# A hybrid encoder block: the recurrent branch's first projection inside the attention loop, head sums in four column groups

### Which function is being tuned?

```python
q, k, v, xr, yr, g_attn, g_lru = jnp.split(h @ w_in, IN_SPLITS, axis=-1)
q = apply_rope(rms_norm(q.reshape(b, s, N_ATTN_HEADS, HEAD_DIM), q_norm_w), positions)   # k likewise
...
o, lse = dilated_window_attention(...)          # 3 groups of 4 heads: (window, dilation) = (128,1), (512,4), (2048,16)
attn = jnp.sum(grp_w[..., None] * jnp.stack(outs), axis=0)      # weights from the softmax denominators
...
xc = lax.conv_general_dilated(xr, conv_w, ...) + conv_b         # depthwise, width 4
a_f, u_f = rglru_coeffs(xc, lru_w_a[0], ...); a_b, u_b = rglru_coeffs(xc, lru_w_a[1], ...)
lru = (h_fwd + h_bwd) * jax.nn.gelu(yr)                         # forward and backward linear scans
merged = sigmoid(g_attn) * (attn @ w_attn_branch) + sigmoid(g_lru) * (lru @ w_lru_branch)
```

### What does the change do?

1. The head sums of squares are made by four quarters of the tokens (256 each) in four column groups, all in one PSUM bank. The square root is one instruction on 128x256; the reciprocal is four of 32x256, which put the quarters back side by side.
2. The x and y projections of recurrent channel 0 (96 matmuls) are issued inside the attention loop, behind the scores of each step, by a table: 10, 8, then 5 to 8 matmuls a step. They collect in PSUM banks that the loop gives up for it (the values' two banks become one); ACT copies the four halves to SBUF (`leave`). The splits of their weights move ahead: the first to the end of the front stage.
3. Behind the loop PE now projects x of channel 1 and the first half of the tokens of its y. The convolution and the GELU of channel 0 read SBUF.
4. In the recurrence's first pass PE has no x projection left and half of the y projection. Some semaphores of that stage are merged.

The core of the diff:

```diff
@@ stage_front: ACT, DVE, PE
-            for h in range(2):
-                nc.scalar.activation(rstd[:, halves[h]], ps_s[ROWS * h:ROWS * (h + 1), h, :], ACT.Sqrt,
-                                     bias=const[0:ROWS, C_EPS:C_EPS + 1]).then_inc(std_ready, 1)
+            nc.scalar.activation(head_std, ps_s[:, 0, 0:quarter], ACT.Sqrt,
+                                 bias=const[:, C_EPS:C_EPS + 1]).then_inc(std_ready, 1)
...
             for i in range(2):
                 b.split_high(act, "vv", 2, i)
+            b.split_high(act, "xy", 0, 0)
             for t in range(4):
                 act.wait_ge(v_ps, V0_TILES + 4 + t + 1)
...
-            nc.vector.reciprocal(rstd[:, :], rstd[:, :]).then_inc(inverted, 1)
+            for n in range(4):
+                nc.vector.reciprocal(rstd[:, n * quarter:(n + 1) * quarter],
+                                     head_std[ROWS * n:ROWS * (n + 1), :]).then_inc(inverted, 1)
...
+            b.split_low(dve, "xy", 0, 0)
             dve.wait_ge(g.acc_free, 24)
...
-                for h in range(2):
-                    last = nc.tensor.matmul(ps_s[ROWS * h:ROWS * (h + 1), h, :], const[:, at:at + ROWS], square[:, halves[h]],
+                for n in range(4):
+                    last = nc.tensor.matmul(ps_s[ROWS * n:ROWS * (n + 1), 0, 0:quarter], const[:, at:at + ROWS],
+                                            square[:, n * quarter:(n + 1) * quarter],
                                             start=(j == 0), stop=(j == n_qk - 1))
@@ stage_attention
-    SCORED, JOIN_AT, SPLIT_AT = 3, TT, (5, 11)
+    SCORED, JOIN_AT = 3, TT
+    SPLIT_AT = {5: (0, 1), 19: (1, 0)}
+    FILL = [10, 8, 5, 5, 5, 5, 5, 5, 6, 6, 6, 6, 0, 8, 8, 8]
+    HALF_FILL = 3 * KC
+    LEAVE_AT = {14: 0, 15: 1, 23: 2}
...
+    values_out = ps_o[:, 0, 0:2 * P]
+    fill_bank = lambda part: ps_e if part == 1 else ps_o[:, 1, :]
...
-                if k >= 2:
-                    pe.wait_ge(o_read, k - 1)
+                if k:
+                    pe.wait_ge(o_read, k)
...
+            def fill(first, count):
+                for i in range(first, first + count):
+                    part, at = divmod(i, HALF_FILL)
+                    k = b.items[("xy", 0)] + part // 2
+                    if at == 0:
+                        pe.wait_ge(b.split_ready, k + 1)
+                        if part >= 2:
+                            pe.wait_ge(fill_out, (1, 3)[part - 2])
+                    c, m = divmod(at, 3)
+                    whi, wlo = (b.shaped(r, "xy", k % 2) for r in (b.hi, b.lo))
+                    w, a = ((whi, g.h_hi), (whi, g.h_lo), (wlo, g.h_hi))[m]
+                    last = nc.tensor.matmul(fill_bank(part), w[:, c, :], a[:, c, part % 2 * HALF:(part % 2 + 1) * HALF],
+                                            start=(at == 0), stop=(at == HALF_FILL - 1))
...
                 if k < len(steps):
                     scores(k)
+                    fill(sum(FILL[:k]), FILL[k])
...
-            b.project(ps_x, "xy", 0, 0, g.h_hi, g.h_lo, (0,))
+            b.project(ps_x, "xy", 1, 0, g.h_hi, g.h_lo, (0,))
             join_out(1)
-            b.project(ps_x, "xy", 0, 0, g.h_hi, g.h_lo, (1,))
+            b.project(ps_x, "xy", 1, 0, g.h_hi, g.h_lo, (1,))
             join_back(1)
-            b.project(ps_y, "xy", 0, 1, g.h_hi, g.h_lo, (0,))
+            b.project(ps_y, "xy", 1, 1, g.h_hi, g.h_lo, (0,))
             for n in range(4):
                 join_spread(1, n)
-            b.project(ps_y, "xy", 0, 1, g.h_hi, g.h_lo, (1,))
...
+            def leave(part):
+                act.wait_ge(fill_done, part + 1)
+                if part == 0:
+                    act.wait_ge(s_ps, 3 * TT)
+                nc.scalar.activation(fill_place(part), fill_bank(part), ACT.Copy).then_inc(fill_out, 1)
...
             join_out(1)
+            dve.wait_ge(fill_out, 2)
+            conv(b, g, dve, chain, 0, g.area[:, 6 * T:7 * T])
             join_gap(1)
+            b.split_low(dve, "xy", 1, 1)
             join_back(1)
             join_scale(1)
-            conv(b, g, dve, chain, 0, ps_x)
-            b.split_low(dve, "xy", 1, 0)
@@ stage_lru, PE
-                b.project(flat(ps_x), kind, n, 0, g.h_hi, g.h_lo)
+                if j:
+                    b.project(flat(ps_x), kind, n, 0, g.h_hi, g.h_lo)
...
                 gates(j, F, "gates_f")
-                pe.wait_ge(sem["gelu_done"], j + 1)
-                if j + 1 < KC:
+                if j:
+                    pe.wait_ge(sem["gelu_done"], j + 1)
+                if j == 0:
+                    b.project(flat(ps_y), kind, n, 1, g.h_hi, g.h_lo, (1,))
+                elif j + 1 < KC:
                     b.project(flat(ps_y), kind, n, 1, g.h_hi, g.h_lo)
```

More of the change, by code:

```diff
@@ L432, in stage_front @@
         pos = pos.bitcast(I32)
+        head_std = g.attn_t[:, 1, 0:quarter]
         xt_six, xt_two = spare[:, 0:6, :], g.k_rest[:, 0:2, :]
@@ L942, in stage_attention @@
         const = g.const
+        values_out = ps_o[:, 0, 0:2 * P]
+        fill_bank = lambda part: ps_e if part == 1 else ps_o[:, 1, :]
+        fill_place = lambda part: g.area[:, (6, 4)[part // 2] * T + part % 2 * HALF:(6, 4)[part // 2] * T + (part % 2 + 1) * HALF]
         flat_t = ps_t[:, :, :].rearrange("p a n -> p (a n)")
@@ L1013, in values @@
                         at = 0 if n < 2 else P
-                        last = nc.tensor.matmul(ps_o[HD * s:HD * (s + 1), k % 2, at:at + P], v[first:end, heads[s]],
+                        last = nc.tensor.matmul(values_out[HD * s:HD * (s + 1), at:at + P], v[first:end, heads[s]],
                                                 prob_t[(2 * k + s) % 4][first:end, n * P:(n + 1) * P],
@@ L1017, in values @@
                 last.then_inc(pv_done, 1)
+            def fill(first, count):
[11 more added lines that the diff above has]
+                                            start=(at == 0), stop=(at == HALF_FILL - 1))
+                    if at == HALF_FILL - 1:
+                        last.then_inc(fill_done, 1)
+                        if part % 2:
+                            pe.wait_ge(fill_done, part + 1)
+                            pe.sem_inc(b.pair_done, 1)
             def join_out(h):
@@ L1023, in join_out @@
                     pe.wait_ge(mixed, 4)
+                else:
+                    pe.wait_ge(fill_out, 2)
                 nc.tensor.matmul(ps_e[:, 0:WINDOW], to0, wide[:, 0, :], start=True, stop=True).then_inc(made, 1)
@@ L1097, in _ @@
                 if u in SPLIT_AT:
-                    b.split_high(act, "xy", 0, SPLIT_AT.index(u))
+                    b.split_high(act, "xy", *SPLIT_AT[u])
+                if u in LEAVE_AT:
+                    leave(LEAVE_AT[u])
                 if u == 2 * (JOIN_AT + 2):
@@ L1101, in _ @@
             evacuate(n_units - 1)
+            leave(3)
+            b.split_high(act, "xy", 1, 1)
             join_gap(1)
-            b.split_high(act, "xy", 1, 0)
         @block.vector
@@ L1331, in direction @@
                                           bias=c4[:, k:k + 1]))
-                nc.scalar.activation(root[:, way, :], recur[:, way, :], ACT.Tanh, scale=c2n[:, k:k + 1],
-                                     bias=c2n[:, k:k + 1]).then_inc(sem["half_tanh"], 1)
-                act.wait_ge(sem["half_tanh"], 2 * j + way + 1)
+                link(nc.scalar.activation(root[:, way, :], recur[:, way, :], ACT.Tanh, scale=c2n[:, k:k + 1],
+                                          bias=c2n[:, k:k + 1]))
             link(nc.scalar.activation(small[:, 0, :], par[:, B_LAM:B_LAM + 16], ACT.Abs))
@@ L1382, in before_root, with after_root @@
                                                in1=xc[:, j % 2, :], op0=ALU.add, op1=ALU.mult).then_inc(sem["ix"], 1)
-            def after_root(j, way, w, u):
+            def after_root(j, way):
                 dve.wait_ge(sem["sqrt"], 2 * j + way + 1)
                 nc.vector.scalar_tensor_tensor(out=root[:, way, :], in0=decay[:, way, :], scalar=1.0,
-                                               in1=root[:, way, :], op0=ALU.add, op1=ALU.mult).then_inc(sem[w], 1)
-                dve.wait_ge(sem[w], j + 1)
+                                               in1=root[:, way, :], op0=ALU.add, op1=ALU.mult).then_inc(sem["weighted"], 1)
+                dve.wait_ge(sem["weighted"], 2 * j + way + 1)
                 dve.wait_ge(sem["ix"], 2 * j + way + 1)
                 nc.vector.scalar_tensor_tensor(out=inp[:, way, :], in0=inp[:, way, :], scalar=0.5,
-                                               in1=root[:, way, :], op0=ALU.mult, op1=ALU.mult).then_inc(sem[u], 1)
-                dve.wait_ge(sem[u], j + 1)
+                                               in1=root[:, way, :], op0=ALU.mult, op1=ALU.mult).then_inc(sem["driven"], 1)
+                dve.wait_ge(sem["driven"], 2 * j + way + 1)
             e, s, s2, q = (small[:, n, :] for n in range(4))
```

21 lines of the change are left out of this document (11 added, 10 removed).

### What does the profiler show before the change?

The page is one execution under the profiler, slowest core; times in us unless marked ns, Lnnn a source line. Parts: engine busy times, 40 slices in busy tenths (PEclk is TensorE's granted clock), DMA queues, the critical chain, the costliest instruction groups (busy, mean ns, idle before and its releaser), DMA issues.

```text
span 2105.1 us, 26382 instructions
## 1 busy us (share of the span) xinstructions
PE 2049.2 (97%) x10199; PEld 1667.9 (79%) x10199; DVE 1603.8 (76%) x1584; ACT 1217.8 (58%) x1133; POOL 189.5 (9%) x145
## 2 busy tenths in 40 slices
PE   6999989999999999998999999999999999999998
PEld 4777977777778888887778888888888888888886
DVE  5776757588865533555999889889888889989985
ACT  4522256377754322434667777777777777777774
POOL 3000000111000000002621011101110011101100
PEclk8999999999999999999999999999999999999999
DMA  8666120322112211237899999999999999999994
GB/s 278 180 181 172 58 61 2 93 64 71 54 66 96 70 50 57 85 126 264 312 357 394 388 389 385 386 394 389 388 383 392 383 389 380 378 395 389 381 379 156
DMA packets 247390, 516.32 MB, mean 245 GB/s; under 512 B 8300, under 2 KB 65048, under 8 KB 247320
## 3 DMA queue, kind: packets, MB, share of 16 engines
q1 hardware_dynamic: 236688, 484.84, 62.8%
q0 software_dynamic: 8032, 24.12, 4.5%
q10 hardware_dynamic: 2600, 6.38, 1.3%
HBM read 487.53 MB, written 16.78 MB: 240 GB/s over the span
## 4 chain that ended last, share of the span: by engine, by line
PE 62%; DVE 2%; POOL 1%; DMA 1%; issue 0%; ACT 0%; POOLq 0%; DVEq 0%; ACTq 0%
PE ps_gu L2510 31%; PE ps_down L2510 16%; PE ps_projected L307 5%; PE ps_projected L2091 4%; PE ps_turn L2505 2%; POOL h_lo L2469 1%; PE ps_branch L1725 1%; DVE h_lo L2328 1%; DVE third_split L2328 1%; PE ps_projected L1750 1%; DMA lru_t<-in_const 0%; PE ps_branch L2053 0%; DMA attn_t<-h_rows,slot_token 0%; PE ps_branch L2034 0%; PE ps_branch L2065 0%
## 5 line engine op out<-in xcount | busy, mean ns | idle before, releaser
L2328 DVE TENSOR_TENSOR h_lo<-tiles,h_hi 128x2048 fp32r<-128x2048 f32 x247 | 554.6, 2286 | 62.9 <-ACT h_hi L2283 61.4
L2283 ACT ACTIVATE h_hi<-tiles 128x2048 fp32r<-128x2048 f32 x252 | 468.8, 1911 | 80.1 <-PE ps_down L2510 42.7
L2328 DVE TENSOR_TENSOR third_split<-tiles,third_split 128x2048 fp32r<-128x2048 f32 x126 | 282.9, 2287 | 38.9 <-ACT third_split L2283 36.0
L2283 ACT ACTIVATE third_split<-tiles 128x2048 fp32r<-128x2048 f32 x128 | 238.1, 1911 | 41.1 <-PE ps_down L2510 24.9
L2510 PE MATMUL ps_gu<-h_hi,moe_x_hi 128*128 128x512 f32 x640 | 251.0, 392 | 3.1 <-POOL h_lo L2469 1.5
L2510 PE MATMUL ps_gu<-h_hi,moe_x_lo 128*128 128x512 f32 x640 | 249.4, 390 | 0.0
L2510 PE MATMUL ps_gu<-h_lo,moe_x_hi 128*128 128x512 f32 x640 | 249.0, 389 | 0.0
L2510 PE MATMUL ps_gu<-third_split,moe_x_hi 128*128 128x512 f32 x768 | 239.7, 393 | 0.0
L307 PE MATMUL ps_projected<-h_hi,hi_ring 128*128 128x512 f32 x480 | 189.1, 394 | 1.7 <-DVE lo_ring L294 0.9
L307 PE MATMUL ps_projected<-h_lo,hi_ring 128*128 128x512 f32 x480 | 187.0, 390 | 0.0
L307 PE MATMUL ps_projected<-h_hi,lo_ring 128*128 128x512 f32 x480 | 186.8, 389 | 0.0
(11 more groups left out here) (380 smaller groups left out, 3770.3 us busy)
## 6 DMA issues: line engine op xcount, KB each, us to landing
tiles<-in_w_gate SPq DMA_DIRECT2D x64, 2048.0 KB, 11.3
tiles<-in_w_up SPq DMA_DIRECT2D x64, 2048.0 KB, 11.8
tiles<-in_w_down SPq DMA_DIRECT2D x64, 2048.0 KB, 11.6
tiles<-in_w_ada SPq DMA_DIRECT2D x24, 1024.0 KB, 8.4
tiles<-in_w_in SPq DMA_DIRECT2D x17, 1024.0 KB, 5.5
tiles<-in_w_in SPq DMA_DIRECT2D x16, 512.0 KB, 6.4
tiles<-in_w_lru_branch SPq DMA_DIRECT2D x8, 1024.0 KB, 5.1
v<-v ACTq DMA_DIRECT2D x48, 128.0 KB, 2.4
```

The source lines that it names most:

```text
L2283: nc.scalar.activation(half(w_hi(t), i), half(raw_tile(g, t), i), ACT.Copy).then_inc(hi_ready, 1)
L2328: nc.vector.tensor_tensor(half(w_lo(t), i), half(raw_tile(g, t), i), half(w_hi(t), i).bitcast(F32), ALU.subtract).then_inc(lo_ready, 1)
```

### How long did it take before?

| | us |
|---|---|
| median of 3 runs | 2108.58 (2108.26 to 2108.68) |
| the profiled execution | 2107.3 |
| its span, first to last instruction | 2105.1 |
| PE busy | 2049.2 (97%) |
| DVE busy | 1603.8 (76%) |
| ACT busy | 1217.8 (58%) |

### What was predicted before the run?

PE was taken as nearly the bound already, with 0.4 us of room per loop step. Terms A to F sum to +3.5 us on the profiled 2107.3; with 1.3 for the median, 2112.1; own range 2108 to 2116, wide 2106 to 2118.

### What happened to the run time?

New time over old: 1.0042, so close to no change.

The changed kernel takes 2116.32 us (median of 6 runs, 2111.81 to 2118.55) where the kernel before takes 2108.42 (6 runs, 2102.97 to 2109.22); the ratio is 1.0042, 95% interval 1.0029 to 1.0055. It is slower by 0.42%, some 9 us. The profiled execution took 2117.05 us (span 2114.9), 9.8 of span more than the one before. The range of 2106 to 2118 holds the median; the forecast of 2112.1 is 4 us short.

The account below looks back on a forecast made before the run.

Parts of the forecast that it names:

- R1: Rival, chance 0.18: the attention loop starts at half clock, losing 3.4 us less 0.4 of slack; 2115.1 us.
- C: Attention loop: takes in 96 matmuls, less recovered idle time and half clock; +13.7 us, bounds 11.5 and 16.5.
- A: Head sums: 12 sums each 0.50 us shorter, root and reciprocals covered by value projections; -5.9 us, bounds -4.5 and -6.3.
- B: End of the front stage: ScalarE splits recurrent weights ahead of its last value copies and ends last; +1.6 us.
- the term of the leftover waits: Attention loop: waits that remain in first steps (1.1), step 11 (0.5) and last transposes (1.2); 2.8 us.
- the credit for the old half clock: Attention loop: 3.0 us that the kernel before lost at granted 0.50, set against the added matmuls.
- D: Behind the attention loop: joins without the earlier split end sooner, so GpSimd's first issue comes earlier; -2.5 us.
- E: Start of the recurrence: PE idles 11.1 us for the crossed copy; 24 fewer matmuls between gate sets; -5.4 us.
- F: First gates of the recurrence: clock at half after PE's idle time; +2.0 us, bounds 1.4 and 3.4.
- R2: Rival, chance 0.14: the crossed copies at the recurrence's start land early, 4.4 us less; 2107.7 us, no change.
- R3: Rival, chance 0.11: faster, with early landing, no cost of bursts and a clock that stays up; 2104.2 us.
- R4: Rival, chance 0.04: the head sums' four column groups don't run side by side, +0.94 us each; 2129.3 us.

Follow-up runs that it names:

- e2: Changed kernel with the head sums of the kernel before, so the projection's move alone; ratio 1.0049 against the kernel before.
- e1: Kernel before with only the head sums by quarters added; 2106.18 us for 2106.39, ratio 0.9998.
- e4: Changed kernel with SyncE holding two adaLN weight fetches until the swapped halves have landed; ratio 1.0036 against the kernel before.
- e9: e8 plus 9 unused matmuls at the end of the front stage, keeping TensorE busy ahead of the loop; ratio 0.9980 against the kernel before.
- e3: Changed kernel with channel 0's gate weights and crossed copy issued early, in the attention stage; ratio 1.0007 against the kernel before.
- e6: Kernel before with head sums by quarters and early issue of channel 0's gate weights and crossed copy; ratio 0.9995 against the kernel before.
- e8: Changed kernel with both early issue of gate weights and crossed copy, and held adaLN fetches; ratio 0.9993 against the kernel before.
- e7: Kernel before with head sums by quarters, early issue of gate weights and crossed copy, and held adaLN fetches; ratio 0.9982 against the kernel before.
- e5: Kernel before with only the early issue of channel 0's gate weights and crossed copy; ratio 0.9999 against the kernel before.

### Why was the prediction right, and where it was not?

The sign of the sum, the mechanism and the range were right: the move loses in the loop what the recurrence's start doesn't give back. The size was not. The forecast was +3.5 us, inside the 4.2 that a measurement does not tell from none, with "same" (0.45) a little likelier than "slower" (0.44); the measured 0.42% is clear of that. The median also lies just outside the forecast's own range (2108 to 2116). The wide range holds it because R1 and C's bound were added, while the largest miss is in A, which they do not stand for: that part is luck. By its steps:

- **A failed.** The size of one head sum was near: 0.41 saved for 0.50. (By the Trainium skill, "TensorE: Matmul & The Clock Gate", Part 3, a round was an estimated 0.61 us; the row chosen in its place has 0.48; this one is at 0.57, between the two.) What failed is the step "I cost at nothing: PE's value projections cover them". The cover was worked out with TensorE where it stood before. Made 4.9 us earlier, TensorE reaches the value projections ahead of a chain that doesn't move with it: swapped halves, rotation, root, reciprocals. Nor do the reciprocals "take no longer than before": 7.06 us for 6.54. In the changed kernel's trace -1.4 was left of -5.9, outside A's bounds; by the times 1.5 us (changed kernel against e2) or 0.4 (e1), neither beyond its interval. The late quarter takes it in the changed kernel's trace (e4 gives 3.5 us back); in e1's trace the crossed copy and the fallen clock do.
- **B held**: +1.31 for +1.6. ScalarE ends last, at 281.2 (four copies in 2.04 us behind the split that waits until 278.21 for its weights):

```profile
278.21 1.06 ACT L285 ACTIVATE hi_ring<-tiles 128x1024 fp32r<-128x1024 f32 x1 [10.18 <-DMA tiles<-in_w_in]
279.18 2.04 ACT L589 ACTIVATE v<-ps_proj 128x512 f32<-128x512 f32 x4
```

- **C was mis-sized**: 96.98 us for 94.7. Of the 2.3, 1.45 is rival R1, whose condition came true: the loop's first 7 us run at granted 0.76 (0.55 in the stretch shown), and e9's loop at full clock takes 95.53. R1's price was 3.0. (The Trainium skill, same page, Part 1, has the throttled state as the default; the trace agrees, 0.55 behind a wait of 2.19 us.) The other 0.8 is the term of the leftover waits. The forecast's busy time, 71.62 + 21.8 + 1.5 - 3.0 = 91.9, is e9's 91.90, so the work, the bursts and the credit for the old half clock held together. But e9's loop is idle for 3.63 us where 2.8 was left. In the changed kernel's trace the first steps wait for 0.73 (forecast 1.1) and the last transposes for 1.22 (1.2), but between them stand four waits of 1.38 in all where 0.5 was put.
- **D and E held**: -2.63 for -2.5, and 11.38 us from GpSimd's first issue to the gates for 11.1. "PE waits those 11.1 us empty-handed" is shown by e3, where the transfer goes and the gates come 11.4 us earlier. **F** too: granted 0.50 for 4.78 us, all busy, 2.4 us for 2.0.
- **R2** (an early landing) did not come: the gates had the crossed copy 9 us after its issue (405.69 to 414.72), for 7.8 forecast. **R3** and **R4** fell: nothing was faster, and the four column groups do run side by side (0.57 us for a round, not 1.92).

What stays open: the 0.90 us behind the second gates, how often the last quarter lands late (waits in the value projections in the traces of the changed kernel and of e3, none in e1 and e6), and how often the clock falls behind the last head sum (in e1 and e6, not in those two).

### What carries over to other kernels?

Work that covers a wait is priced twice when it moves: where it goes, and at the wait it leaves bare; here the bare transfer cost 11 us until it was issued a stage earlier. A saving on the bounding engine can be taken by the next transfer that it meets, as it was here, so look for that transfer before booking the gain. Where the clock falls in a short wait, a few unused matmuls in it can pay: they bought 1.4 us of the new loop, and up to 2.5 of the old one. One trace can have such a fall and another with the same loop not (e8 and e4, e7 and e5), so compare several before giving it a price.

### What the chip did that was not expected

- A 128 KB copy issued 0.17 us ahead of two 1 MB fetches of another queue landed after 8.9 us (9.1 in e3, 5.5 in e6); with the fetches held behind it the slowest took 3.3 (3.5 in e7). Its issue took 1.72 us where others take 0.6, but the fetches are not the cause of that: with them held it took 1.50 (e4) and 1.69 (e7).
- The length of a wait does not tell by itself whether the clock falls. A wait of 3.06 us left the clock at 1.00 (gates of e1), one of 3.50 had it at 0.50 (gates of e3); ahead of the loop it fell behind a wait of 2.19 in the changed kernel and stayed up behind one of 2.09 in e4, whose loop takes 95.55 us:

```profile
278.08:373.63 95.55, 91.91 (x837) 72.76 (x837) 59.37 (x262) 59.52 (x169) 0.00 (x0) 1.00 0.01 2
```
